# Decoder block on eight cores: two of four local-attention turnings moved in between the two tiles of a projection chunk

## What was changed

`pair_chunk` gets an argument `between`, called after the past tile and before the own tile (an unused argument goes). The turning of the second block (`swa_turn(1)`) moves from ahead of K3's second half to between its two tiles, and that of the fourth block (`swa_turn(3)`) from ahead of V2's second half to between its two tiles. The programs of ScalarE and VectorE are unchanged.

```diff
-            def pair_chunk(c, banks, part, free=None, signal=False):
+            def pair_chunk(c, banks, part, free=None, between=None):
                 for b, (hi, lo) in enumerate(((past_hi, past_lo), (own_hi, own_lo))):
+                    if b and between is not None:
+                        between()
                     if free is not None:
                         pe.wait_ge(*free[b])
                     ins = half_panel(c, bank[banks[b]][:, :], hi, lo, part)
...
             swa_scores(2)
             swa_weighted(0)
-            swa_turn(1)
-            pair_chunk(K3 + 1, (0, 1), 1)
+            pair_chunk(K3 + 1, (0, 1), 1, between=lambda: swa_turn(1))
             swa_scores(3)
             swa_turn(2)
             swa_weighted(1)
...
             rotated("k3_0", 11)
             rotated("k3_1", 12)
             swa_weighted(2)
-            swa_turn(3)
-            pair_chunk(V2 + 1, (2, 0), 1)
+            pair_chunk(V2 + 1, (2, 0), 1, between=lambda: swa_turn(3))
             swa_weighted(3)
```

## The computation

```python
h = rmsnorm(x, g_mix)
proj = jnp.einsum('bsd,de->bse', h, w_in)          # q/k/v of 3 dilation groups, local q/k/v, gates
qb, kb = rope(qb, positions), rope(kb, positions)
ob, _ = banded_attention(qb, kb, vb, SWA_WINDOW, sink=sink)
# banded_attention: p = exp(s - m); den = sum(p) + exp(sink - m); o = (p / den) @ v
```

## Baseline

| | before |
|---|---|
| median of 3 runs | 407.63 us (407.51 to 407.95) |
| the profiled execution's own time | 407.25 us |
| its span on the slowest core | 405.4 us |
| TensorE busy (matmul) | 397.2 us, 98% |
| TensorE weight load busy | 333.0 us, 82% |
| VectorE busy | 312.4 us, 77% |
| ScalarE busy | 271.3 us, 67% |
| mean granted clock of TensorE, by core | 0.996 to 0.999 |
| chain that ended last | PE 89%, DVE 7%, ACT 2% |

### Its profile

One profiled execution on the slowest core, in us unless ns is written; L12 is line 12 of the kernel. 1 busy time (PEld: TensorE's weight loads), 2 busy tenths in 40 slices (PEclk: granted clock), 3 DMA queues, 4 the chain that ended last, 5 costly groups with the idle time before them and its releaser, 6 DMA issues.

```text
span 405.4 us, 5856 instructions; the slowest of 8 cores (404.7 to 405.4 us)
## 1 busy us (share of the span) xinstructions
PE 397.2 (98%) x2293; PEld 333.0 (82%) x2293; DVE 312.4 (77%) x445; ACT 271.3 (67%) x366; POOL 2.7 (1%) x7
## 2 busy tenths in 40 slices
PE   8999999999999999999999999999999999999994
PEld 4888888988877778777799898989988888888883
DVE  1798867569987848799864799874469988998885
ACT  3783714266655495877793757885568988888772
POOL 0010000000000000000000000000000000000000
PEclk9999999999999999999999999999999999999998
DMA  8999240059995925856679998989499999999901
GB/s 198 332 329 338 69 156 0 2 162 311 301 266 206 308 107 178 234 210 209 210 231 310 334 341 294 322 253 337 137 296 321 342 336 346 337 339 349 324 3 52
DMA packets 17051, 98.64 MB, mean 243 GB/s; under 512 B 2304, under 2 KB 3584, under 8 KB 6144
## 3 DMA queue, kind: packets, MB, share of 16 engines
q1 hardware_dynamic: 16592, 97.55, 73.3%
q10 hardware_dynamic: 432, 0.73, 0.6%
HBM read 97.74 MB, written 0.52 MB: 242 GB/s over the span
## 4 chain that ended last, share of the span: by engine, by line
PE 89%; DVE 7%; ACT 2%; issue 1%; POOL 0%; DVEq 0%; POOLq 0%
PE bank L1201 14%; PE bank L1208 13%; PE bank L1203 12%; PE bank L1169 5%; PE bank L1184 5%; PE bank L1185 5%; PE bank L1188 5%; PE bank L1641 4%; PE bank L1650 4%; PE bank L1646 4%; DVE w_lo L749 3%; PE bank L1495 2%; PE bank L1496 2%; PE bank L1497 2%; PE bank L1214 2%; PE bank L1228 2%
## 5 line engine op out<-in xcount | busy, mean ns | idle before, releaser
L749 DVE TENSOR_TENSOR w_lo<-raw,w_hi 128x1024 fp32r<-128x1024 f32 x168 | 196.6, 1221 | 37.7 <-ACT w_hi L389 36.5
L389 ACT ACTIVATE w_hi<-raw 128x1024 fp32r<-128x1024 f32 x168 | 167.6, 1052 | 30.8 <-PE bank L1208 8.8
L1201 PE MATMUL bank<-w_hi,own_hi 128*128 128x512 f32 x208 | 79.7, 401 | 0.0
L1203 PE MATMUL bank<-w_hi,own_lo 128*128 128x512 f32 x176 | 68.8, 391 | 0.0
L1208 PE MATMUL bank<-w_lo,own_hi 128*128 128x512 f32 x208 | 55.8, 390 | 0.0
L1208 PEld LDWEIGHTS bank<-w_lo,own_hi 128*128 128x128 f32 x208 | 39.1, 188 | 8.3
L1201 PEld LDWEIGHTS bank<-w_hi,own_hi 128*128 128x128 f32 x208 | 38.9, 188 | 8.5 <-issue 1.2
L1203 PEld LDWEIGHTS bank<-w_hi,own_lo 128*128 128x128 f32 x176 | 33.1, 188 | 6.3
L1184 PE MATMUL bank<-w_hi,mem_hi 128*128 128x256 f32 x64 | 18.5, 289 | 0.0
L1495 PE MATMUL bank<-mem_hi,w_hi 128*128 128x256 f32 x64 | 18.4, 287 | 0.0
L877 DVE TENSOR_TENSOR rope_a<-bank,cos_t 128x512 f32<-128x512 f32 (+1 forms) x18 | 10.4, 578 | 10.3 <-PE bank L1188 7.0
(11 more groups left out here) (210 smaller groups left out, 685.5 us busy)
## 6 DMA issues: line engine op xcount, KB each, us to landing
raw<-in_weights SPq DMA_DIRECT2D x84, 1024.0 KB, 10.7
x_feat<-in_x_turned SPq DMA_DIRECT2D x8, 320.0 KB, 10.5
gates<-in_gate_bias SPq DMA_DIRECT2D x1, 1024.0 KB, 9.8
raw<-in_weights SPq DMA_DIRECT2D x1, 768.0 KB, 9.5
past_raw<-in_x_turned SPq DMA_DIRECT2D x1, 512.0 KB, 13.6
gain<-in_g_mem SPq DMA_DIRECT2D x1, 512.0 KB, 11.5
gain<-in_g_cross SPq DMA_DIRECT2D x1, 512.0 KB, 13.8
mem_tile<-in_mem SPq DMA_DIRECT2D x1, 512.0 KB, 15.1
```

The source lines that it names most:

```text
L389: act.activation(w_hi_t[c % W_RING][:, cols], raw[RAW_SLOT[c]][:, cols], ACT.Copy).then_inc(w_hi, 1)
L749: dve.tensor_tensor(w_lo_t[c % W_RING][:, cols], raw[RAW_SLOT[c]][:, cols], w_hi_t[c % W_RING][:, cols].bitcast(F32), ALU.subtract).then_i ...
L1201: pe.matmul(dst, hi[:, 4 * part + k, :], whi, start=part == 0 and k == 0, stop=False)
L1203: pe.matmul(dst, lo[:, 4 * part + k, :], whi, start=False, stop=False)
```

## Expected

The prediction took TensorE, busy 98% of the span, to bound the kernel through its instruction order and few waits. Removing the 0.64 us wait, less 0.1 for switching, gave about 0.5 us: 407.63 to 407.1 us, range 406.5 to 408.0.

## Timing with the edit

Run time stayed within half a per cent, down by 0.15%.

| | before | after |
|---|---|---|
| median of 22 runs each | 407.63 us | 407.06 us |
| after to before | | 0.9985, 95% interval 0.9978 to 0.9991 |
| the profiled execution's own time | 407.25 us | 406.89 us |
| its span on the slowest core | 405.4 us | 405.1 us |
| chain that ended last | PE 89%, DVE 7%, ACT 2% | PE 96%, DVE 2%, ACT 1% |

The kernel is 0.57 us faster, 0.15%; the interval allows 0.4 to 0.9 us. In every comparison here some executions of one kernel or of both lie 20 us and more above the rest; the ratios leave them out.

The account below looks back on a forecast made before the run.

Parts of the forecast that it names:

- the 0.64 us is worth its length: TensorE's idle time before the second block's turning at 128.61, waiting for ScalarE's copy of k2_0; predicted to go away, 0.64 us.
- a turning between tiles costs up to 0.1 us: Second block's turning between K3's tiles: switching between products and transposes in a new place may cost up to 0.1 us.
- the third block's norm still ends in time: VectorE's norm, shifted by all of 2.1 us, would end at 134.5; the third block's turning wants it at 134.7.
- the bound of 134.5: End of the third block's norm on VectorE if shifted by all of 2.1 us.
- V2's first output ends near 151.9: ScalarE's output of V2, moved later, would end near 151.9; V3's own tile needs it at 152.55, leaving 0.6 us.
- The forecast risk: ScalarE's queue slips further, V3's own tile and gates wait some 1.5 us: 408.6 us; slower by over 0.2% given 0.17.
- shows no such wait, so I count nothing for it: Fourth block's turning, moved between V2's tiles: no wait like the second block's stands before it, so nothing was counted.
- its rival: ScalarE's queue delays V3's own tile, then the gates, by some 1.5 us: 408.6 us; slower by over 0.2% given 0.17.

## Afterwards

### Why the time fell as predicted, and what the prediction left out

The kernel became 0.57 us faster (407.63 to 407.06 us, 0.9985 with an interval of 0.9978 to 0.9991). The main cause is a wait that went away: TensorE had idled 0.64 us ahead of the second block's turning, until ScalarE had copied the turning of K2's first tile (k2_0) out of the PSUM bank, and with one tile of 2.87 us put ahead of the turning the copy was long done. Lines of the kernel before (start, length, engine) show what had kept ScalarE: K2's turning, then the weight split, behind which the copy began at 127.89:

```profile
125.71 1.03 PE L1169 MATMUL bank<-ident,rot 128*128 128x128 f32 x8
125.99 1.99 ACT L389 ACTIVATE w_hi<-raw 128x1024 fp32r<-128x1024 f32 x2
```

Point by point:

- **That TensorE's order sets the time here, and the 0.64 us is worth its length.** Right. The wait is gone from the trace. Taking it away by another means, with ScalarE's copy ahead of its weight split and the fourth block's turning moved, gave the same 0.9985. The Trainium skill says in Perfetto Trace Analysis (the section Tensor Engine Instruction) that ScalarE and VectorE are strictly first in, first out. The trace agrees: K2's turning had ended by 126.7, and its copy began only at 127.89, as the split ahead of it ended.
- **That a turning between tiles costs up to 0.1 us, for the second block only.** Slightly undersized. By the starts of TensorE's instructions the second block's move gained 0.58 of the 0.64 us, so it cost 0.06, and the fourth block's, counted at nothing, lost 0.10 us; the sum is 0.48 us, where 0.64 - 0.1 = 0.54 was forecast, with the 0.1 an estimate that stood on no measured number.
- **That the third block's norm still ends in time.** Right. It ended at 133.9, earlier than the bound of 134.5, since in the kernel before ScalarE had idled 0.56 us ahead of the third block's exponent, which took up part of the delay, and the turning that needs it ran at 134.74 with no idle time.
- **That V2's first output ends near 151.9, ahead of V3's own tile at 152.55.** Right: two outputs from 151.25 in 1.24 us, so the first near 151.9, and the tile began at 152.72 without a wait. The forecast risk, V3's tile waiting and 408.6 us, did not come.
- **That the fourth block's turning "shows no such wait, so I count nothing for it".** This is the step that failed. That its move gains nothing by itself holds: moved alone, that turning gave 1.0009 (0.9998 to 1.0019). As an account of what the change does it doesn't. The prediction followed the delay of the second block's turning to the third block's norm and to V2's outputs, and left out the copy of K3's turning, which stands between them in ScalarE's order. That copy comes 1.51 us later, at 144.32 in place of 142.81, since VectorE has no idle time from the third block's norm to the fourth block's maximum and hands the delay on; and the fourth block's turning, in the bank that this copy frees, would have been next at about 143. With the second block's turning moved alone TensorE idled 1.9 us there, and the kernel was 0.54% slower than before, about 2.2 us. Moving the fourth block's turning puts a tile of 2.86 us in front of it and hides that. The effects don't add: +0.54% and +0.09% alone, -0.15% together. That the forecast time came out all the same is luck in this point: the change happened to hold the move that keeps the gain.
- **That a delay costs what it lasts.** The forecast priced its rival so. The runs with a long wait show more. With two more copies ahead of the copy of k2_0 in the kernel before, TensorE's wait grew by 0.96 us and the time by 2.3 us, since on three of eight cores the granted clock fell after the wait, which cost the slowest of them 1.6 us. The Trainium skill says in TensorE: Matmul & The Clock Gate (Part 1: The HAM clock gate) that the clock has two levels, half and full, and that activity is what releases the throttle. The trace agrees on the levels: with the second block's turning moved alone, the slowest core shows 1.00 from 142 to 144 us, 0.50 from 146 to 148, and 1.00 again from 150 to 152.

Where did the delay that the change makes go? Into the time that the moved tile gives: the fourth block's turning now stands at 145.94, after the late copy of K3's first tile. And ahead of the second block's turning there is room to spare: with 1.0 us more work for ScalarE ahead of the copy of K2's turning the changed kernel stayed at 0.9989 (0.9976 to 1.0001) of before, TensorE had no wait, and ScalarE's idle time ahead of its next copy only shrank from 2.46 to 1.51 us.

### What to carry to other kernels

- A wait of the critical engine for a copy that stands behind other work in its engine's order goes away in two ways: put work of the critical engine ahead of the wait, or the copy ahead of the other work. Both gave the same here, each with the fourth block's turning moved as well; without that move both were slower than before, by 0.54% and 0.62%.
- When a step moves later, follow it through the order of every engine to the next place where the critical engine needs something from there, in its *old* and its new place. The part of a change that gains nothing alone may be what lets the other part gain.
- Run each part alone. Two parts at +0.54% and +0.09% made -0.15% together.

### What the runs showed of the hardware that was not expected

Idle times of 1.6 to 1.9 us on TensorE, between stretches in which it was always busy, were followed by a granted clock of half (1.2 GHz) for some 3 us, but not on every core. With a wait of 1.9 us at the same instruction on all eight cores it fell on two (granted clock 0.62 and 0.63 from 146 to 150, 1.00 on the other six). With the same wait in the kernel that copies ahead of the split it fell on five (0.72 from 144 to 150), with the wait of 1.6 us on three (0.76 from 127 to 134). Each fall cost the slowest core 1.6 us in the products behind it, as much as the wait itself or nearly so. The wait of 0.64 us of the kernel before shows none in its trace (1.00 on all eight cores from 127 to 134). Whether it never does is open: in two other executions of that kernel (408.47 and 407.93 us) one core has a mean clock of 0.993, close to the 0.991 to 0.994 of the cores with a fall, and there is no trace of them. Since the time is that of the slowest core, a fall on two of eight is paid in full. What makes it come on one core and not on the next with the same wait stays open.
